# The first two weight panels of a decoder block come tile by tile, between the input tiles

## The diff under test

Panels 0 and 1 are stored a second time, as eight pieces of 128 KB: piece k holds tile k of both panels. SyncE issues these pieces in turn with input tiles 2 to 7; ScalarE issues the norms and input tiles 0 and 1. The last piece comes as two transfers of half its size. ScalarE splits the weight tile (256 columns) and then the input tile for each k, VectorE makes both rests, and TensorE does the six products of a tile together, with the products by rests one tile behind. GpSimd has no part in the first two panels and does three memsets that VectorE did. There are nine products of ones at the start instead of ten, and the second 2 MB of `w1` is issued behind panels 4 and 5.

```diff
-X_EARLY = 6
-WARM = 10
+WARM = 9
...
-        wraw = [place(f"wraw{i}", [P, 8, P], at=at_wlo + 4096 * i) for i in range(RING)]
+        wraw_all = place("wraw", [P, RING, 8, P], at=at_wlo)
+        wraw = [wraw_all[:, i] for i in range(RING)]
+        wraw_pair = wraw_all[:, 0:2]
...
+        pair_in = [sem(f"first_panels_tile{k}_in") for k in range(KT - 1)]
+        pair_hi, pair_lo = sem("first_panels_tiles_hi"), sem("first_panels_tiles_lo")
...
-            def half_panel(i, landed):
-                sp.dma_start(wraw[0][:, 4 * i:4 * i + 4], panels[0].rearrange("p (k m) -> p k m", k=8)[:, 4 * i:4 * i + 4]).then_inc(landed, 16)
-
             def input_tile(k):
                 sp.dma_start(xs[:, k, :], xT[k]).then_inc(x_in[k], 16)
 
-            input_tile(0)
-            half_panel(0, first_in)
-            half_panel(1, w_in[0])
-            input_tile(3)
-            input_tile(5)
-            panel(1)
-            input_tile(7)
+            def first_panels_tile(k):
+
+                sp.dma_start(wraw_pair[:, :, k], first[k].rearrange("p (o m) -> p o m", o=2)).then_inc(pair_in[k], 16)
+
+            first_panels_tile(0)
+            first_panels_tile(1)
+            for k in range(2, KT - 1):
+                input_tile(k)
+                first_panels_tile(k)
+            input_tile(KT - 1)
+            for o in range(2):
+                sp.dma_start(wraw[o][:, KT - 1], first[KT - 1][:, P * o:P * o + P]).then_inc(w_in[o], 16)
             panel(2)
             panel(3)
             sp.dma_start(gns[:], w_gn).then_inc(gn_in, 16)
@@ -589,12 +593,12 @@
             sp.dma_start(w2k[:, :, 0, :], w2[0]).then_inc(cmp_in, 16)
             sp.dma_start(w2k[:, :, 1, :], w2[0]).then_inc(cmp_in, 16)
             sp.dma_start(w2v[:], w2[1]).then_inc(cmp_in, 16)
-            for i in range(2):
-                sp.dma_start(w1s[i][:], w1[i]).then_inc(cmp_in, 16)
+            sp.dma_start(w1s[0][:], w1[0]).then_inc(cmp_in, 16)
             sp.dma_start(cstb[:], cst[:, 0:2 * P + 2 * T]).then_inc(cst_in, 16)
             sp.dma_start(tables[:], cst[:, 3 * P + 2 * T:]).then_inc(cst_in, 16)
             panel(RING)
             panel(RING + 1)
+            sp.dma_start(w1s[1][:], w1[1]).then_inc(cmp_in, 16)
             token_pairs(sp, 1)
...
-            for got, done, half in ((first_hi, first_lo, slice(0, 4)), (w_hi, w_lo, slice(4, 8))):
-                pool.wait_ge(got, 1)
-                nc.gpsimd.tensor_tensor(wlo[:, 0, half], wraw[0][:, half], whi[:, 0, half].bitcast(F32), ALU.subtract).then_inc(done, 1)
+            for g in range(G):
+                nc.gpsimd.memset(kn_l[g][GROUP[1 - g]].bitcast(F32), 0.0).then_inc(zero_done, 1)
+                pool.wait_ge(zero_done, g + 1)
+            nc.gpsimd.memset(sq_lo[1][GROUP[0]].bitcast(F32), 0.0).then_inc(zero_done, 1)
+            pool.wait_ge(zero_done, G + 1)
...
-            for k in (1, 2, 4, 6):
+            for k in (0, 1):
...
-            def first_half(i, landed, done):
-                act.wait_ge(landed, 16)
-                A(whi[:, 0, 4 * i:4 * i + 4], wraw[0][:, 4 * i:4 * i + 4], ACT.Copy).then_inc(done, 1)
-
             act.wait_ge(small_in, 16)
             for k in range(KT):
-                if k == 3:
-                    first_half(1, w_in[0], w_hi)
-                if k == X_EARLY:
-                    split(1)
+                if k < KT - 1:
+                    act.wait_ge(pair_in[k], 16)
+                    A(whi[:, 0:2, k], wraw_pair[:, :, k], ACT.Copy).then_inc(pair_hi, 1)
+                else:
+                    act.wait_ge(w_in[0], 16)
+                    act.wait_ge(w_in[1], 16)
+                    A(whi[:, 0:2, k], wraw_pair[:, :, k], ACT.Copy).then_inc(w_hi, 2)
                 act.wait_ge(x_in[k], 16)
                 A(hh[:, k], xs[:, k], ACT.Copy, scale=nrm[:, 0, k:k + 1]).then_inc(h_hi, 1)
-                if k == 0:
-                    first_half(0, first_in, first_hi)
...
-            for g in range(G):
-                V.memset(kn_l[g][GROUP[1 - g]].bitcast(F32), 0.0).then_inc(zero_done, 1)
-            V.memset(sq_lo[1][GROUP[0]].bitcast(F32), 0.0).then_inc(zero_done, 1)
-
             dve.wait_ge(small_in, 16)
             for k in range(KT):
+                if k < KT - 1:
+                    dve.wait_ge(pair_hi, k + 1)
+                else:
+                    dve.wait_ge(w_hi, 2)
+                ins = V.tensor_tensor(wlo[:, 0:2, k], wraw_pair[:, :, k], whi[:, 0:2, k].bitcast(F32), ALU.subtract)
+                if k < KT - 1:
+                    ins.then_inc(pair_lo, 1)
+                else:
+                    ins.then_inc(w_lo, 2)
                 dve.wait_ge(h_hi, k + 1)
                 V.scalar_tensor_tensor(out=hl[:, k], in0=xs[:, k], scalar=nrm[:, 0, k:k + 1], in1=hh[:, k].bitcast(F32),
                                        op0=ALU.mult, op1=ALU.subtract).then_inc(h_lo, 1)
-            dve.wait_ge(w_lo, 1)
-            dve.wait_ge(w_hi, 2)
-            V.tensor_tensor(wlo[:, 1], wraw[1][:], whi[:, 1].bitcast(F32), ALU.subtract).then_inc(w_lo, 1)
...
             def rounded(k):
-                pe_.wait_ge([first_hi, w_hi][k // 4], 1)
+
+                if k < KT - 1:
+                    pe_.wait_ge(pair_hi, k + 1)
+                else:
+                    pe_.wait_ge(w_hi, 2)
                 pe_.wait_ge(h_hi, k + 1)
-                M(b0[:], whi[:, 0, k, :], hh[:, k, :], start=(k == 0), stop=False)
+                for o, b in enumerate((b0, b1)):
+                    M(b[:], whi[:, o, k, :], hh[:, k, :], start=(k == 0), stop=False)
 
             def weight_low(k):
-                pe_.wait_ge([first_lo, w_lo][k // 4], 1)
-                return M(b0[:], wlo[:, 0, k, :], hh[:, k, :], start=False, stop=False)
-
-            def input_low(i):
-                pe_.wait_ge(h_lo, i + 1)
-                return M(b0[:], whi[:, 0, i, :], hl[:, i, :], start=False, stop=(i == KT - 1))
-
-            def second_rounded(i):
-                pe_.wait_ge(h_hi, i + 1)
-                M(b1[:], whi[:, 1, i, :], hh[:, i, :], start=(i == 0), stop=False)
-
-            def second_input_low(i):
-                pe_.wait_ge(h_lo, i + 1)
-                return M(b1[:], whi[:, 1, i, :], hl[:, i, :], start=False, stop=(i == KT - 1))
-
-            for i in range(X_EARLY):
-                rounded(i)
-                if i < 2:
-                    product_of_ones(RT)
-                if i >= 1:
-                    weight_low(i - 1)
-                if i >= 2:
-                    input_low(i - 2)
-            weight_low(X_EARLY - 1)
-            input_low(X_EARLY - 2)
-            input_low(X_EARLY - 1)
-            pe_.wait_ge(w_hi, 2)
-            for i in range(X_EARLY):
-                second_rounded(i)
-            for i in range(X_EARLY - 1):
-                second_input_low(i)
-            for i in range(X_EARLY, KT):
-                rounded(i)
-                second_rounded(i)
-                ins = weight_low(i)
-            ins.then_inc(w_used, 1)
-            second_input_low(X_EARLY - 1)
-            for i in range(X_EARLY, KT):
-                ins = input_low(i)
-            filled(ins, ("pan", 0))
-            for i in range(X_EARLY, KT - 1):
-                second_input_low(i)
-            pe_.wait_ge(w_lo, 2)
-            for k in range(KT):
-                ins = M(b1[:], wlo[:, 1, k, :], hh[:, k, :], start=False, stop=False)
-            ins.then_inc(w_used, 1)
-            filled(second_input_low(KT - 1), ("pan", 1))
+
+                if k < KT - 1:
+                    pe_.wait_ge(pair_lo, k + 1)
+                else:
+                    pe_.wait_ge(w_lo, 2)
+                for o, b in enumerate((b0, b1)):
+                    ins = M(b[:], wlo[:, o, k, :], hh[:, k, :], start=False, stop=False)
+                    if k == KT - 1:
+                        ins.then_inc(w_used, 1)
+
+            def input_low(k):
+
+                pe_.wait_ge(h_lo, k + 1)
+                for o, b in enumerate((b0, b1)):
+                    ins = M(b[:], whi[:, o, k, :], hl[:, k, :], start=False, stop=(k == KT - 1))
+                    if k == KT - 1:
+                        filled(ins, ("pan", o))
+
+            rounded(0)
+            for i in range(2):
+                product_of_ones(RT)
+            for k in range(1, KT):
+                rounded(k)
+                weight_low(k - 1)
+                input_low(k - 1)
+            weight_low(KT - 1)
+            input_low(KT - 1)
...
+    first = np.ascontiguousarray(panels[0:2].reshape(2, P, KT, P).transpose(2, 1, 0, 3).reshape(KT, P, 2 * P))
```

More of the change, by code:

```diff
@@ L228, in unit, with block_kernel @@
     return p, bg // G, bg % G, r, run
-def block_kernel(nc, xT, panels, w_gn, norms, rel_bias, pe, w1, b1, w2, onehot, cst, outT):
+def block_kernel(nc, xT, first, panels, w_gn, norms, rel_bias, pe, w1, b1, w2, onehot, cst, outT):
     with ExitStack() as ctx:
@@ L469, in block_kernel @@
         zero_done = sem("zero_halves")
```

(9 more changed lines are left out.)

## What the kernel has to compute

```python
def rmsnorm(x, g):
    xf = x.astype(jnp.float32)
    y = xf * lax.rsqrt(jnp.mean(xf * xf, axis=-1, keepdims=True) + EPS)
    return y * g.astype(jnp.float32)
...
        h = rmsnorm(x, norm_attn[layer])
        proj = h @ w_in[layer]
        q_n, kv_n, g_n, qkv_s, g_m = jnp.split(proj, split_at, axis=-1)
        o_nsa = nsa_attention(
...
        o_sb = stick_breaking_attention(qkv[:, :, 0], qkv[:, :, 1], qkv[:, :, 2])
        merge = jax.nn.sigmoid(g_m.reshape(b, t, 2, D_MODEL))
        mixed = merge[:, :, 0] * (o_nsa @ w_up_nsa[layer]) + merge[:, :, 1] * (o_sb @ w_up_sb[layer])
        x = x + mixed @ w_out[layer]
        h = rmsnorm(x, norm_mlp[layer])
        x = x + jnp.square(jax.nn.relu(h @ w_ff1[layer])) @ w_ff2[layer]
    return rmsnorm(x, norm_final)
```

## Where the time went without the edit

| what | value |
|---|---|
| time of the program, median of 3 runs | 777.85 us (776.78 to 779.47) |
| span of the profiled execution, first to last instruction | 774.5 us |
| TensorE matmul busy | 762.7 us, 98% |
| VectorE, ScalarE, GpSimd busy | 510.6, 396.1, 276.8 us |
| mean granted TensorE clock | 0.999 of full speed |
| chain that ended last: TensorE, VectorE, ScalarE, DMA | 89%, 4%, 2%, 2% |

### One profiled run, no edit

How to read it: one execution, slowest core, us unless ns; L and a number is a source line. 1 busy time by engine, 2 the same in 40 slices (tenths; PEclk the granted TensorE clock), 3 DMA queues, 4 the chain that set the end, 5 groups by cost and what they waited for, 6 DMA issues and landing times.

```text
span 774.5 us, 11305 instructions
## 1 busy us (share of the span) xinstructions
PE 762.7 (98%) x3958; PEld 630.0 (81%) x3958; DVE 510.6 (66%) x1047; ACT 396.1 (51%) x742; POOL 276.8 (36%) x358
## 2 busy tenths in 40 slices
PE   8999999999999999999999999999999999999996
PEld 6878888888877787778888888888888888888895
DVE  8456557787757676635444888778777777876334
ACT  6333324688956566565245665444444444443421
POOL 2265524511113332246556443333333322233630
PEclk9999999999999999999999999999999999999999
DMA  9843013210150111134332333332223333332213
GB/s 345 316 146 146 1 58 105 83 55 28 35 157 28 55 41 43 41 105 156 108 108 82 109 108 110 110 96 94 87 89 98 110 108 109 110 109 83 98 39 109
DMA packets 26004, 77.78 MB, mean 100 GB/s; under 512 B 3710, under 2 KB 6966, under 8 KB 25695
## 3 DMA queue, kind: packets, MB, share of 16 engines
q1 hardware_dynamic: 23868, 74.72, 28.6%
q10 hardware_dynamic: 2083, 2.37, 1.0%
HBM read 73.90 MB, written 2.13 MB: 98 GB/s over the span
## 4 chain that ended last, share of the span: by engine, by line
PE 89%; DVE 4%; ACT 2%; DMA 2%; issue 1%; POOL 1%; DVEq 0%; SPq 0%; ACTq 0%
PE bank L1600 29%; PE bank L2016 20%; PE bank L1988 11%; PE bank L1990 5%; PE bank L1922 2%; DMA wraw<-in_panels 2%; PE bank L1904 2%; PE bank L1836 2%; PE bank L1956 2%; PE bank L1960 2%; PE bank L1961 2%; PE bank L1881 2%; PE bank L1854 1%; PE bank L1612 1%; PE bank L1613 1%
## 5 line engine op out<-in xcount | busy, mean ns | idle before, releaser
L661 POOL TENSOR_TENSOR wlo<-wraw,whi 128x256 fp32r<-128x256 f32 x336 | 260.7, 807 | 458.1 <-ACT whi L702 375.3
L702 ACT ACTIVATE whi<-wraw 128x1024 fp32r<-128x1024 f32 x75 | 78.5, 1054 | 25.8 <-PE bank L2016 16.0
L1600 PE MATMUL bank<-hh,wlo 128*128 128x512 f32 x304 | 81.0, 396 | 1.3 <-POOL wlo L661 0.6
L1600 PE MATMUL bank<-hl,whi 128*128 128x512 f32 x304 | 80.6, 392 | 0.0
L1600 PE MATMUL bank<-hh,whi 128*128 128x512 f32 x304 | 79.6, 391 | 0.0
L1600 PEld LDWEIGHTS bank<-hh,wlo 128*128 128x128 f32 x304 | 55.4, 188 | 13.6 <-issue 1.2
L1600 PEld LDWEIGHTS bank<-hh,whi 128*128 128x128 f32 x304 | 56.6, 188 | 11.7
L1600 PEld LDWEIGHTS bank<-hl,whi 128*128 128x128 f32 x304 | 56.4, 188 | 11.7 <-issue 0.2
L2016 PE MATMUL bank<-r_l,whi 128*128 128x512 f32 x224 | 57.9, 390 | 0.0
L2016 PE MATMUL bank<-r_h,wlo 128*128 128x512 f32 x224 | 56.3, 392 | 0.0
L2016 PE MATMUL bank<-r_h,whi 128*128 128x512 f32 x224 | 55.7, 389 | 0.0
(11 more groups left out here) (316 smaller groups left out, 1639.7 us busy)
## 6 DMA issues: line engine op xcount, KB each, us to landing
wraw<-in_panels SPq DMA_DIRECT2D x100, 512.0 KB, 3.3
land<-in_panels SPq DMA_DIRECT2D x13, 512.0 KB, 4.1
w1k<-in_w SPq DMA_DIRECT2D x1, 2048.0 KB, 10.2
w1v<-in_w SPq DMA_DIRECT2D x1, 2048.0 KB, 16.2
svraw<-in_panels SPq DMA_DIRECT2D x4, 512.0 KB, 5.4
hank<-bias_by_distance SPq DMA_DIRECT2D x4, 512.0 KB, 6.3
x_res<-in_xT SPq DMA_DIRECT2D x4, 512.0 KB, 4.3
out_dram<-x_res SPq DMA_DIRECT2D x12, 128.0 KB, 1.8
```

Source lines behind the costliest of these rows:

```text
L661: ins = nc.gpsimd.tensor_tensor(wlo[:, s, k:k + 2], wraw[s][:, k:k + 2], whi[:, s, k:k + 2].bitcast(F32), ALU.subtract)
L702: A(whi[:, s], wraw[s][:], ACT.Copy).then_inc(w_hi, 1)
L1600: ins = M(b[:, cols], lhs, (xl if a == 1 else xh)[:, row + k, cols], start=(m == 0), stop=(m == 23))
```

## A guess before measuring

The prediction took the span as bound by TensorE, busy 98% of it. It summed 1.2 us surviving at the sum of squares and 0.6 us at panel 4 to 1.8 us gained, giving 776.0 us, range 774.2 to 777.9.

## Measured

The edit hardly moved the run time (+0.25%).

The changed kernel takes 779.17 us (median of 20 runs, 776.91 to 781.08), the kernel before 777.1 us (20 runs, 775.82 to 779.53). The ratio is 1.0025, 95% interval 1.0017 to 1.0032: slower by about 2 us. The profiled execution of the changed kernel has a span of 775.4 us and took 777.17 us, so it is one of the quicker ones; against the 774.5 us of before it shows 0.9 us of the loss. The timeline shows where these come from, and the experiments show the rest.

The account below looks back on a forecast made before the run.

Parts of the forecast that it names:

- The start of TensorE, forecast near 4.9 us: First product of panel 0: input scaling from 3.57 us and a short split ahead let TensorE start near 4.9 us, before 5.68.
- TensorE stays the slowest if the transfers keep up: First two panels: a tile asks 1.38 us of TensorE, about 1.1 us each of ScalarE and VectorE; end near 16.6 us.
- 4.9 + 11.5: First two panels: TensorE's start near 4.9 us, plus 50 products at 0.23 us each, 11.5 us.
- The sum of squares, forecast to be ready perhaps 0.8 us earlier: Sum-of-squares product: its chain hangs on ScalarE's later value-panel work and moves by less than the panels, perhaps 0.8 us.
- The 1.2 us that were to survive there: At the sum-of-squares product: about 1.2 us of the 2.2 us gained in the first two panels was to remain.
- The wait of 0.62 us for panel 4, forecast to vanish: Panel 4: half of the 4 MB compression weights queued ahead now go behind it, so TensorE's 0.62 us wait should vanish.
- strongest way to slower: First panels: 128 KB pieces in 512-byte packets, fifteen issues in a row, arrive late; TensorE held 3 us longer; 780.7 us.

## Review

### Why the prediction was wrong

The forecast was 776.0 us (774.2 to 777.9), faster by 1.8 us. Measured were 779.17 us, slower by 2 us. The change of 0.25% is inside the "within 0.3%" to which the forecast gave its largest chance, 0.53, but on the other side of zero.

**The main cause.** The new pieces of the first two panels have rows of 512 bytes, and with them the equally busy DMA engines moved 342 GB/s in place of 393 between 8 and 14 us, all transfers of that time included. Value panel 3, behind them in the same queue, could be split only at 16.94 us in place of 13.95. VectorE's sum of squares, which starts behind that panel's low half, was ready at 26.84 us in place of 24.76, and TensorE idled 1.92 us ahead of its product. By this the span of an execution at full clock became 0.9 us longer. In 14 of 20 runs the mean granted clock was lowered as well, and those took 2.4 us more (779.6 against 777.2 us); the one profile of such an execution of this kernel shows half clock for 6.8 us right behind the idle stretch. Two changes show the cause from either end. With the third group of value products moved into the idle time and all transfers left as they were, the time was 776.02 us, and none of 11 runs lost its clock. With rows of 1 KB and the issue of the value panels as late as in the changed kernel, it was 775.92 us. Neither is slower than the kernel before beside them, at 776.62 us (ratios 0.999 and 0.9998, where the changed kernel measured again had 1.0021). In the profile with 1 KB rows the sum of squares was ready at 25.41 us: 1.43 of the 2.08 us of delay are gone, and what holds up the other 0.65 us was not tried. Such landings vary by about a microsecond between executions, so this share is rough; the times are of 11 and 12 runs.

**The start of TensorE, forecast near 4.9 us.** It started at 5.84, against 5.68 before. The input tile was scaled only at 5.11 us (4.39 + 0.72), since it waited 0.39 us for its transfer behind the split of the weights, and the nine products of ones stood ahead of it on TensorE until 5.84. These began 0.34 us later than before (1.83 in place of 1.49 us), as the cast that makes their ones took VectorE 0.57 us in place of 0.23. The first tile was not the sole thing that the start had hung on.

**"TensorE stays the slowest if the transfers keep up", and the two panels end 2.2 us earlier.** From the second tile on TensorE did stay the slowest: the remaining 46 products ran without a hole, 8.00 to 18.5 us, 0.23 us each. But the transfers did not keep up at the second tile, which kept TensorE waiting until 8.00 us, so the stage ended 0.55 us earlier and not 2.2. (The forecast's own terms, 4.9 + 11.5, give an end at 16.4 us, where it wrote 16.6.) Filling that wait with products of ones changed neither the time (778.54 us) nor the clock.

**The sum of squares, forecast to be ready perhaps 0.8 us earlier.** This is the step that turned the sign. The forecast tied the chain to ScalarE's work on the value panels and had no term for the landing of these panels in its sum. The chain hung on the landing of panel 3 instead and became 2.08 us later. The 1.2 us that were to survive there became a loss of 1.73 us (product at 26.97 in place of 25.24).

**The wait of 0.62 us for panel 4, forecast to vanish.** It did: GpSimd began on panel 4's low half at 30.17 us and needed about 2.8 us for it (half of 5.59 us for two panels), while TensorE came to it at 35.55 us. The loss of 1.73 us is 0.95 us at panel 4, and 0.62 us of the difference is this wait. Although panel 4 was issued later than before (18.03 in place of 16.31 us), its low half was ready near 33.0 us in place of 34.5, which by itself is more than the 0.62 us. The moved compression weights, which no longer all stood ahead of it, were not tried alone, so that the gain is theirs is argued and not shown.

**The clock.** The forecast had no term for it. Measured again, the changed kernel's median was 1.6 us above that of the kernel before (778.4 against 776.77 us). At a mean clock of 0.997 and above the two differ by about 0.85 us (777.48 us in 5 runs against 776.63 in 31); the rest goes with the runs of lowered clock. With eight products of ones in the idle stretch none of 11 runs lost its clock, but the time was still 778.11 us: the value panels came yet later in the profiled execution, for a reason that was not found. The kernel before had a lowered mean clock too, in 4 of 35 runs (778.9 to 779.8 us), though its profiled execution shows no wait at the sum of squares; where those runs lost it is not known.

**The other side that it named.** The prediction named late 512-byte pieces that hold TensorE by the value panels as its strongest way to slower, at 780.7 us with a chance of 0.09 (777.85 + 3 would be 780.85). That is close to what happened, except that TensorE waited for the sum of squares behind the panels and lost its clock there. So the cost was seen and priced, but given a small chance and no part in the sum, although the change of rows can be read from the layout: 1 MB in rows of 512 bytes in place of 2 and 4 KB, on DMA engines whose busy share stood at 1.05 before.

### What to carry to other kernels

When a transfer is cut into pieces, compare the length of its contiguous rows before and after, and follow what stands behind it in the queue: here the same bytes in shorter rows delayed the value panels that came behind them. An idle stretch of TensorE can cost more than its own length, because the products behind it may run at half clock: here, behind 1.9 us of it, 14 of 20 runs lost part of their clock and took 2.4 us more than the others. A single profile can miss this, so look at the granted clock of every run. Work that is ready can be put ahead of a late product, which here gave back the whole loss.

### What the runs showed of the hardware

The granted clock fell to 0.50 for about 7 us behind 1.9 us without products in the profiled execution of 778.5 us, and for about 3.4 us behind 1.5 us in that of the kernel with 1 KB rows; it did not fall in another profiled execution of the changed kernel with the same 1.9 us. From 8 to 14 us, at DMA shares of 0.97 to 1.04, the five profiled executions with 512-byte rows in these pieces moved 313 to 354 GB/s; the two with 1 KB rows moved 385 and 386 (1.05 and 1.06), and the layout before 393 (1.05). Input tiles and value panels are in these figures as well. A piece with two rows per partition took SyncE 0.54 us to issue, with one row 0.43 us. The landing of the same value panels varied between executions by about a microsecond (panel 3 split at 16.94 in one and, with only products of ones added on TensorE, at 17.95 us in another).
